# Front of a hybrid encoder kernel: all weight casts issued at once, the first five groups straight into the weight ring, fourteen row tiles loaded together, values two pieces behind scores

## The diff under test

- The weights are laid out on the host as [group, k, 128, 512], and each group is cast by one DMA in pieces of 512 elements (two DMAs of 256-element pieces before, for the gate and the feed-forward input groups).
- The first five groups are cast into the ring slots, not into scratch; they are stored to scratch from there ahead of the first ring load.
- Casts are not paced by use: seven stand ahead of all else, and two more behind each early row tile's rstd on POOL; all 33 are in POOL's list ahead of the first woven stage.
- All fourteen early row tiles have a buffer of their own (in mx, aT, cT, zT, qT, xin, xw) and are loaded without waits; qT is cleared by POOL behind the last tile's scale. The small tables are loaded right behind the tiles; the bias tables (`hload`) wait until the row tile in their place was scaled.
- In the first three attention weaves `pv` runs two pieces behind the score. The first ten transposes are copied out by ACT, not DVE. A few later loads and norms (block 4) stand at other places.

```diff
-        self.cast_upto(4)
+        self.cast_upto(NSLOT + 2)
         self.put("memsets")
         self.put("eload", 0)
+        self.put("ident")
         self.put("gmix")
...
+        for n in range(1, len(EARLY)):
             self.put("eload", n)
+        self.put("consts", ("rbias", "bg16", "cw", "cm", "cvt"))
         kv = self.kv_units((0, 1, 2))
         for n in range(len(EARLY) + 2):
             if n < len(EARLY):
                 self.square("e", *EARLY[n])
+                self.cast_upto(NSLOT + 2 * (n + 2))
             if 1 <= n <= len(EARLY):
                 self.scale("e", *EARLY[n - 1])
-                if n - 1 + 5 < len(EARLY):
-                    self.put("eload", n - 1 + 5)
...
-        self.cap = len(self.wseq)
+        self.cast_upto(len(self.first_use))
+        self.put("clearq")
         for h in range(NH):
             self.put("hload", h)
-        self.put("consts")
...
-        self.weave(self.z_units((0, 1, 2)), self.attn_chunks(1), extras=self.conv_behind_z(1))
+        self.weave(self.z_units((0, 1, 2)), self.attn_chunks(1, behind=2), extras=self.conv_behind_z(1), behind=2)
         self.weave(self.q_units(2), self.trs(3))
-        self.weave(self.kv_units((3,)), self.attn_chunks(2, (0, 1)))
-        self.weave(self.z_units((3,)), self.attn_chunks(2, (2, 3)))
+        self.weave(self.kv_units((3,)), self.attn_chunks(2, (0, 1), behind=2), behind=2)
+        self.weave(self.z_units((3,)), self.attn_chunks(2, (2, 3), behind=2), behind=2)
...
             while ns < len(sides) and (last or at[ns] <= done + 1e-9):
-                if post is not None:
-                    post()
+                while len(posts) >= behind:
+                    posts.pop(0)()
                 pre, post = sides[ns]
                 pre()
+                posts.append(post if post is not None else lambda: None)
                 ns += 1
...
         while self.loaded < min(u - keep + NSLOT, len(self.wseq)):
             li = self.loaded
-            self.cast_upto(self.first_use.index(self.wseq[li]) + 1)
+            if li == NSLOT:
+                for k in range(NSLOT):
+                    self.put("wstore", k, self.wseq[k])
             self.put("wload", li, self.wseq[li])
...
+                    dst = ring[first_groups.index(g)][:, :] if g in first_groups else weight_src(g)
+                    handle.dma_start(out=by_k(dst), in_=weight_in(g)).then_inc(cast_in[g], 16)
+                elif name == "clearq":
+                    pool.wait_ge(scaled, at["scaled", "e", *EARLY[-1]])
+                    handle.memset(qT[:, :, :, :], 0.0).then_inc(q_cleared, 1)
...
                 elif name == "hload":
                     h = a[0]
+                    if stage_after[h] is not None:
+                        sp.wait_ge(scaled, at["scaled", "e", *EARLY[stage_after[h]]])
...
                 elif name == "q":
                     b, hc, t, _ = a
-                    act.wait_ge(cleared, 1)
+                    act.wait_ge(q_cleared, 1)
```

More of the change, by code:

```diff
@@ L106, in __init__ @@
         self.first_use = list(dict.fromkeys(self.wseq))
-        self.use = self.loaded = self.cast = 0
-        self.cap = 1
+        self.use = self.cast = 0
+        self.loaded = NSLOT
         self.group_done = {}
@@ L160, in wnext @@
     def wnext(self, expect, keep=0):
-        early = (4, 5, 6, 8, 8, 11, 11, 12, 12, 13)
         u = self.use
-        self.cast_upto(early[u] if u < len(early) else 14 + (u - len(early)) * 3 // 4)
         assert self.wseq[u] == expect, (self.wseq[u], expect)
-        while self.loaded < min(u - keep + NSLOT, len(self.wseq), self.cap):
+        while self.loaded < min(u - keep + NSLOT, len(self.wseq)):
             li = self.loaded
-            self.cast_upto(self.first_use.index(self.wseq[li]) + 1)
+            if li == NSLOT:
+                for k in range(NSLOT):
+                    self.put("wstore", k, self.wseq[k])
             self.put("wload", li, self.wseq[li])
@@ L192, in later, with weave @@
         self.waiting.append([n, fn])
-    def weave(self, units, sides, lead=0.0, until=1.0, extras=()):
+    def weave(self, units, sides, lead=0.0, until=1.0, extras=(), behind=1):
         total = float(sum(w for w, _ in units))
@@ L198, in weave @@
         extras = sorted(extras, key=lambda x: x[0])
-        done, ns, nx, post = 0.0, 0, 0, None
+        done, ns, nx, posts = 0.0, 0, 0, []
         for w, f in units + [(0, None)]:
@@ L214, in weave @@
                 done += w
-        if post is not None:
+        for post in posts:
             post()
@@ L231, in scale @@
         self.norm_scaled[v] = n
-        if kind == "m" or (kind == "e" and EARLY.index((b, i)) % 5 == 0):
+        if kind == "m" or (kind == "e" and (b, i) == EARLY[0]):
             self.xin_free = n
@@ L354, in bg_units, with attn_chunks @@
         return [(8, lambda c=c: unit(c)) for c in range(4)]
-    def attn_chunks(self, b, tiles=range(4)):
-        sides = []
+    def attn_chunks(self, b, tiles=range(4), behind=1):
+        sides, none = [], (lambda: None, None)
         for i in tiles:
@@ L365, in attn_chunks @@
                 sides.append(self.attn_side(b, i, o, some, every, m == 0, m == len(olist) - 1))
-                if m == 0 and i > 0:
+                if m == behind - 1 and i > 0:
                     sides.append((lambda i=i: self.tr("a", b, i - 1), None))
-        return sides + ([(lambda: None, None), (lambda: self.tr("a", b, 3), None)] if 3 in tiles else [])
+        return sides + ([none] * behind + [(lambda: self.tr("a", b, 3), None)] if 3 in tiles else [])
     def attn_side(self, b, i, o, some, every, first, last):
@@ L504, in pre_extras, with slow_load, slow_norm @@
         return out
-    def pre_slow(self, b, i0):
-        return [(0.02 + 0.5 * k + 0.24 * n, lambda k=k, f=f: f(b, i0 + k))
-                for k in range(2) for n, f in enumerate((self.pre_load, lambda b, i: self.pre_norm(b, i, 6)))]
+    def slow_load(self, at, b, i):
+        return [(at, lambda: self.pre_load(b, i))]
+    def slow_norm(self, at, b, i):
+        return [(at, lambda: self.pre_norm(b, i, 3))]
     def trs(self, b):
@@ L515, in build @@
         NB, NBT = self.NB, self.NBT
-        self.cast_upto(4)
+        self.cast_upto(NSLOT + 2)
         self.put("memsets")
         self.put("eload", 0)
+        self.put("ident")
         self.put("gmix")
-        self.put("eload", 1)
-        self.put("ident")
-        for n in range(2, 5):
+        for n in range(1, len(EARLY)):
             self.put("eload", n)
+        self.put("consts", ("rbias", "bg16", "cw", "cm", "cvt"))
         kv = self.kv_units((0, 1, 2))
@@ L535, in build @@
                 kv.pop(0)[1]()
-        self.cap = len(self.wseq)
+        self.cast_upto(len(self.first_use))
+        self.put("clearq")
         for h in range(NH):
             self.put("hload", h)
-        self.put("consts")
[L540 to L543, removed]
+        self.put("consts", ("gffn", "gfin"))
+        hx = [(0.3 + 0.085 * h, lambda h=h: self.put("head", h)) for h in range(NH)]
+        hx.append((0.95, lambda: self.put("constw")))
         self.weave(kv + self.q_units(1), [], extras=hx)
-        self.weave(self.z_units((0, 1, 2)), self.attn_chunks(1), extras=self.conv_behind_z(1))
+        self.weave(self.z_units((0, 1, 2)), self.attn_chunks(1, behind=2), extras=self.conv_behind_z(1), behind=2)
         self.weave(self.q_units(2), self.trs(3))
-        self.weave(self.kv_units((3,)), self.attn_chunks(2, (0, 1)))
-        self.weave(self.z_units((3,)), self.attn_chunks(2, (2, 3)))
-        self.weave(self.bg_units(1) + self.merge_units(1), [], extras=self.pre_slow(4, 0))
+        self.weave(self.kv_units((3,)), self.attn_chunks(2, (0, 1), behind=2), behind=2)
+        self.weave(self.z_units((3,)), self.attn_chunks(2, (2, 3), behind=2), behind=2)
+        self.weave(self.bg_units(1) + self.merge_units(1), [],
+                   extras=self.slow_load(0.02, 4, 0) + self.slow_norm(0.5, 4, 0) + self.slow_load(0.72, 4, 1))
         self.put("move")
@@ L552, in build @@
         self.weave(self.wout_units(1), [],
-                   extras=self.conv_extras(2) + [(0.3 + 0.23 * i, lambda i=i: self.put("spill", i)) for i in range(4)])
+                   extras=self.conv_extras(2) + self.slow_norm(0.3, 4, 1) + [(0.3 + 0.23 * i, lambda i=i: self.put("spill", i)) for i in range(4)])
         for i in range(4):
@@ L558, in build @@
             if b < NB:
-                self.weave(self.bg_units(b) + self.merge_units(b), [], extras=self.pre_slow(4, 2) if b == 2 else ())
-                self.weave(self.q_units(b + 1) + self.wout_units(b), self.trs(nt))
+                self.weave(self.bg_units(b) + self.merge_units(b), [], extras=() if b > 2 else (
+                    self.slow_load(0.02, 4, 2) + self.slow_norm(0.5, 4, 2) + self.slow_load(0.72, 4, 3)))
+                self.weave(self.q_units(b + 1) + self.wout_units(b), self.trs(nt), lead=0.2 if b == 2 else 0.0,
```

(99 more changed lines are left out.)

## The computation

```python
def mixer(xn, w_in, b_gate, rpb, conv_w, w_attn_branch, w_conv_branch, w_out):
    proj = xn @ w_in                                   # 1024 -> 5120: q k v u bg cg gates
    q, k, v, u, bg, cg, gl = split(proj)
    a = neighbourhood_attention(q, k, v, rpb)          # 8 heads x 64, 8 x 16 window on a grid 64 wide
    c = bg * short_conv(cg * u, conv_w)                # depthwise, width 3
    g_a, g_c = split(sigmoid(gl + b_gate))
    return (g_a * (a @ w_attn_branch) + g_c * (c @ w_conv_branch)) @ w_out

x = x + mixer(rms_norm(x), ...)
x = x + swiglu(rms_norm(x), w_ffn_in, w_ffn_down)      # D_FF 2816
y = rms_norm(x)
```

## The kernel as it stood

| | |
|---|---|
| time, median of 3 runs | 4804.43 us (4801.79 to 4807.7) |
| time of the profiled execution | 4806.97 us |
| its span, slowest core | 4805.3 us |
| PE busy | 4638.0 us, 97% |
| q0, POOL's DMA queue, in 0 to 600 us | 47392 packets, 31.98 MB, 50.2% of the 16 engines |
| PE busy in 0 to 600 us | about 455 us |
| PE busy in 600 to 4805 us | about 4183 us |

### Its profile

One profiled execution on the slowest core, in us unless ns is written; L12 is line 12 of the kernel. 1 busy time (PEld: TensorE's weight loads), 2 busy tenths in 40 slices (PEclk: granted clock), 3 DMA queues, 4 the chain that ended last, 5 costly groups with the idle time before them and its releaser, 6 DMA issues.

```text
span 4805.3 us, 74157 instructions; the slowest of 8 cores (4793.5 to 4805.3 us)
## 1 busy us (share of the span) xinstructions
PE 4638.0 (97%) x26296; PEld 2277.1 (47%) x26296; DVE 2267.9 (47%) x3613; ACT 1364.2 (28%) x2113; POOL 552.0 (11%) x904
## 2 busy tenths in 40 slices
PE   4788999999999999999999999999999999999998
PEld 2343445454444445454545454545444444445443
DVE  4343545454545444444545454545454544445443
ACT  2322323232232323223222232322223222222211
POOL 2001010101111010101010101010101101010200
PEclk8999999999999999999999999999999999999999
DMA  9969954545545454545454545454554545445543
GB/s 205 158 142 212 196 195 146 189 155 176 175 160 171 162 182 158 170 168 181 151 186 148 191 138 188 150 192 149 183 164 170 173 158 181 157 163 172 186 159 128
DMA packets 181668, 815.34 MB, mean 170 GB/s; under 512 B 16320, under 2 KB 63040, under 8 KB 117184
## 3 DMA queue, kind: packets, MB, share of 16 engines
q1 hardware_dynamic: 102528, 664.31, 41.0%
q0 software_dynamic: 78784, 146.29, 13.6%
HBM read 797.43 MB, written 76.02 MB: 182 GB/s over the span
## 4 chain that ended last, share of the span: by engine, by line
PE 92%; DMA 3%; issue 1%; DVE 1%; ACT 1%; SPq 1%; another core or an unknown queue 1%; POOL 0%; DVEq 0%; ACTq 0%; POOLq 0%
PE ps L888 69%; PE ps L986 15%; PE ps L1003 3%; PE ps L1018 2%; PE ps L921 2%; DMA sb_ring<-s_win 1%; DMA sb_xin<-x 1%; DMA sb_xw<-x 1%; SPq L800 0%; ACT sb_pexp L1106 0%; DVE sb_pT L1270 0%; DMA y<-sb_xw 0%; DMA s_x<-sb_xw 0%; DMA sb_ring<-s_wout 0%
## 5 line engine op out<-in xcount | busy, mean ns | idle before, releaser
L888 PE MATMUL ps<-sb_mx,sb_ring 128*128 128x512 bf16 x6688 | 1495.4, 379 | 0.3 <-DVE sb_hT L1246 0.3
L888 PE MATMUL ps<-sb_xnT,sb_ring 128*128 128x512 bf16 (+1 forms) x6112 | 1370.3, 379 | 27.7 <-ACT sb_tmp L1089 21.0
L888 PEld LDWEIGHTS ps<-sb_mx,sb_ring 128*128 128x128 bf16 x6688 | 651.4, 98 | 722.9 <-issue 1.1
L888 PEld LDWEIGHTS ps<-sb_xnT,sb_ring 128*128 128x128 bf16 x6112 | 592.3, 98 | 731.3 <-issue 56.5
L986 PE MATMUL ps<-sb_ring,sb_hT 128*128 128x512 bf16 x3520 | 787.9, 379 | 0.0
L1099 ACT ACTIVATE sb_tmp<-ps 128x512 f32<-128x512 f32 x440 | 262.6, 597 | 948.6 <-PE ps L888 948.3
L986 PEld LDWEIGHTS ps<-sb_ring,sb_hT 128*128 128x128 bf16 x3520 | 340.7, 98 | 381.6 <-issue 1.4
L1240 DVE SCALAR_TENSOR_TENSOR sb_tmp<-sb_tmp,ps 128x512 f32<-128x512 f32 x440 | 302.5, 688 | 458.9 <-ACT sb_tmp L1099 458.3
L1217 DVE SCALAR_TENSOR_TENSOR sb_tmp<-sb_tmp,ps 128x512 f32<-128x512 f32 x320 | 219.6, 687 | 585.0 <-PE ps L888 556.3
L850 POOL TENSOR_SCALAR sb_st<-sb_st 128x1 f32<-128x1 f32 x244 | 54.6, 224 | 3419.7 <-ACT sb_xntm L1052 2629.0
L1089 ACT ACTIVATE sb_tmp<-ps,sb_bg 128x512 f32<-128x512 f32 x320 | 219.5, 687 | 664.8 <-PE ps L888 601.5
(11 more groups left out here) (98 smaller groups left out, 3079.8 us busy)
## 6 DMA issues: line engine op xcount, KB each, us to landing
sb_ring<-s_wfi SPq DMA_DIRECT2D x220, 1024.0 KB, 5.7
sb_ring<-s_win SPq DMA_DIRECT2D x200, 1024.0 KB, 7.6
sb_ring<-s_wfd SPq DMA_DIRECT2D x80, 768.0 KB, 4.3
sb_ring<-s_wfd SPq DMA_DIRECT2D x80, 640.0 KB, 4.0
sb_ring<-s_wbr SPq DMA_DIRECT2D x40, 1024.0 KB, 5.4
sb_ring<-s_wout SPq DMA_DIRECT2D x40, 1024.0 KB, 11.0
y<-sb_xw POOLq DMA_DIRECT2D x76, 512.0 KB, 6.7
sb_xw<-x POOLq DMA_DIRECT2D x72, 512.0 KB, 8.8
```

Source lines behind the costliest of these rows:

```text
L888: ins = handle.matmul(out_ap, l, m, start=(start and k == 0), stop=(stop and k == n - 1), skip_group_check=not (start and stop))
```

## On the chip

Run time went up by 0.85%.

The changed kernel is slower: its ratio to the kernel before is 1.0085, 95% interval 1.006 to 1.0109, some 40 us more. The profiled execution took 4845.75 us (span 4844.2 us) against 4806.97 us (span 4805.3 us). The median of all five runs, 4896.08 us, is not used here: in some runs of this study, of the kernel before too, the cores of one die ran at a lower clock, and the ratios leave those out.

A forecast was written before the change was run, and what follows sets the result against it. PE was taken to bound the kernel from 600 us on, unchanged, with the change acting before that. Terms +66 - 32 - 20 = +14 us, a little more for bias tables, gave 4822 us, range 4735 to 4870.

The forecast's parts named there:

- Direction and mechanism: First 600 us: early tiles' rstd stands behind casts at POOL's full queue of about 16; slower by over 0.2% given 0.53.
- How long the rows were held: Row tiles on POOL: about 17 casts must land first, so the last tile is normed near 26 + 17 x 9 = 180 us.
- the 9 us: Time per cast while POOL's queue is full: 50.2% of 600 us for 33 groups, kept for the longer pieces.
- From the last tile to attention: Clearing qT and the queries wait for the last tile, normed near 180 us; attention starts near 190 us.
- +66: Cost at the front: attention starts near 190 us and not 124, less what PE does not regain.
- Values two pieces behind: First 600 us: hides most of PE's 39.4 us wait for the exponentials' product ahead of the values, -32 us.
- What faster casting frees later: Earlier casts leave DMA free for loads behind 300 us, 18 us idle in 340 to 400; shares -20 with the front.
- What the forecast hoped for at the front: Weight waits at 30 to 50 and 66 to 96 us lose their scratch round trip; part of the -20 us.
- The sum: Whole kernel: +66 - 32 - 20 = +14 us, a little more for waiting bias tables, 4822 us.
- The other outcome that was named: Casts drain in 6 us each or the queue holds more: no loss, about 4745 us; faster by over 0.2% given 0.37.
- Longer pieces did not make casts cheaper: Casts in the first 600 us: pieces twice as long carry the same bytes, so 9 us per cast was kept.

## Review

### Why the prediction was right, and where its terms were off

The cause of the slowdown is that POOL's DMA queue was full while the rows still needed POOL. The changed kernel lists 33 casts ahead of the fourteenth row tile's rstd, the queue held fifteen, and so the tiles were normed at the pace at which casts landed: POOL stood 166.8 us between 22 and 213 us, the last tile was scaled at 212.8 us, and the first score came at 238.4 us, where it came at 123.6 before. With every cast where it was, but the early rstd and the clearing of qT taken off POOL, the first score came at 84.9 us and the kernel took 4756.38 us, against 4845.75 us for the changed kernel and 4806.97 us for the kernel before (profiled runs all three; the first of these kernels does two small operations on DVE for each early rstd and leaves out its power of -0.5). With the rstd and the clearing left on POOL, and only 16 of the 33 casts ahead of them, the first score came at 82.3 us and the lowest run took 4754.22 us.

**Direction and mechanism: right.** The forecast was read from three rows of the kernel before: two casts 14 and 20 us apart on POOL with nothing between them in its list. That was read as a full queue of about 16 casts. In the old order no row waited behind it; the change put the row path there. The wait at the full queue, and all that it held up, came as forecast. In four kernels with these casts the sixteenth went out 0.3 to 0.4 us after the first had landed, though POOL had come to it at times from 14.8 to 23.6 us.

**How long the rows were held: under-sized, 180 us said, 212.8 measured.** The forecast let 17 casts land from 26 us on, at 9 us each. The queue held 15 and not 16, so 18 had to land, but the first had landed by 27.4 us, and 17 were left behind it: this error cost next to nothing. The term that was mis-sized is the 9 us. It is the time that the casts took of the DMA engines (50.2% of 600 us, by 33), as though nothing else used the engines. From the sixteenth at 27.75 us to the last at about 210.9 it was 183 / 17 = 10.8 us from one issue to the next, some 30 us more in all, since other loads and the stores of the first five groups ran on the same engines. Their shares in 28 to 211 us of the changed kernel, POOL's queue and that of SP:

```profile
q0 software_dynamic: 16078, 16.22, 78.7%
q1 hardware_dynamic: 3790, 14.24, 28.5%
```

78.7% of 183 us for 16,078 pieces is 9.2 us for each 1,024 of them, so the 9 us were right as a share of the engines and wrong as a pace. With the row path off POOL, other transfers had 39.2% in 27 to 247 us, and the pace was 12.9 us. The longest gap, 29.86 us, falls where the stores do.

**From the last tile to attention: under-sized, 10 us said, 25.6 measured.** The forecast counted the clearing and the queries. But the copies of the values and eight bias tables, 2.5 us of DVE each, also stand behind the last scale in DVE's list. In the kernel before, two of the tables were made while PE stood waiting for weights, and the others between the copies of values. PE stood 67.9 us in one piece for a copy of values that needed no late row. With only 24 casts ahead of the last tile's rstd the same part took 158.4 - 121.8 = 36.6 us. Together the delay of the first score was +114.8 us, not +66.

**Values two pieces behind: right, slightly under-sized.** -32 us said. Alone, in the kernel before, this part took the time from 4803.82 to 4765.09 us (lowest runs), 39 us less, with PE's wait for the product down from 39.4 to 5.2 us. It is more than the wait removed less the new ones (34.2 - 11.5 = 22.7 us). The rows show one thing more that goes the same way: the granted clock was 0.89 and 0.81 of full speed in 120 to 160 and 160 to 200 us before, and 1.00 in both with the values two behind. How much of the remainder is the clock was not taken apart.

**What faster casting frees later: -20 said, -33.6 measured behind the first output projection, and that is luck.** In the changed kernel PE lost under 2 us from 393 to 600 us at a DMA share of 0.52. But this gain came from the delay: a PE that comes late meets freer DMA engines. In slices of 15 us, DMA first falls below nine tenths at 375 us in the changed kernel, and at 480 us in the one with the row path taken off POOL. Where the first score came at 84.9 us, the stretch behind the first output projection was 43.4 us longer than in the changed kernel (4476.3 against 4432.9), and the one ahead of it 20.7 us: 64.1 of 153.5 us were given back. That 4476.3 is also 9.8 us more than the 4466.5 us of the kernel before, so without the delay there was on balance no gain there. What the forecast hoped for at the front was real, and hidden by the stall: with the row path off POOL the first score came 38.7 us earlier than before (84.9 against 123.6), by all that the change does at the front together. These are rows of PE in the timeline of that kernel, with DMA at a share of 1.04 in 300 to 400 us:

```profile
316.75 5.27 PE L889 MATMUL ps<-sb_xnT,sb_ring 128*128 128x512 bf16 x16 [6.41 <-DMA sb_ring<-s_win]
350.30 5.56 PE L889 MATMUL ps<-sb_xnT,sb_ring 128*128 128x512 bf16 x16 [21.37 <-DMA sb_ring<-s_win]
387.99 7.02 PE L889 MATMUL ps<-sb_ring,sb_mx 128*128 128x512 bf16 x23 [5.34 <-DMA sb_ring<-s_wout]
```

That the remaining casts are what held these ring loads is read from the shares, and not shown: no run had casts left out.

**The sum.** +66 - 32 - 20 = +14 us, and 4822 us in all, was forecast; by the milestones it is +114.8 - 42.3 - 33.6 = +38.9 us, and 4845.75 us. Every term was too small, the cost most of all; the errors partly cancel, one gain came out of the loss itself, and so the time stayed within the range of 4735 to 4870 us. The other outcome that was named, a last tile normed by 100 to 120 us and 4745 us in all, did not come: the casts drained more slowly than assumed, and the queue held fewer.

**Longer pieces did not make casts cheaper: right.** POOL's queue in 0 to 600 us, changed kernel:

```profile
q0 software_dynamic: 31760, 31.98, 48.9%
```

A third fewer packets than before (47392), the same 31.98 MB, and nearly the same time, 48.9% against 50.2% of the 16 engines: 148 ns a packet against 102 (share x 9600 us / packets).

What was left to win: with nothing but the values two pieces behind the kernel before took 4765.09 us, and all of the change with no more than 16 casts ahead took 4754.22 us (lowest runs). So the rest of the change (direct casts into the ring, fourteen loads at once, no pacing) is worth about 10 us without the stall, and costs 80 with it. The 10 us are within what these runs can tell apart: the ratios, 0.9823 and 0.9833, overlap, and by the medians (4766.01 and 4772.87 us) the order is the other way. In that kernel PE waited 52.6 us for weights in 0 to 600 us, as long as in the kernel before (52.3 us), while in the changed kernel it waited for none: once the stall was gone, the ring was late again.

### What to carry to other kernels

Here GpSimd, issuing DMAs, stood when its queue was full, and everything behind them in its list stood too, whatever it was for. Count how many issues stand ahead of an operation on the critical path, and keep that below what the queue holds, or give that operation to an engine that issues none; look for gaps that end in "issue" at an engine with nothing to wait for. And price a delay through every in-order list that it reaches: here it went from POOL to DVE to PE, and stopped units that needed nothing from it.

### What the runs showed of the hardware

- GpSimd's queue held fifteen casts of 1,024 pieces: the sixteenth stood 6.01 us in the changed kernel, 4.00 us with 16 casts ahead of the last tile's rstd and 12.25 us with the row path off POOL, each time till 0.3 to 0.4 us after the first cast had landed (at 27.4, 27.2 and 26.8 us). An issue took some 0.87 us while there was room, and mostly 6 to 30 us with the wait in front of it when there was none. The Trainium skill, "DMA: Bandwidth & Descriptors", section "Issuing engines are not separate DMA queues", calls the time to initiate a DMA usually small beside the DMA itself; the trace agrees while there is room (0.87 us for casts that went 10.8 us apart), and not behind a full queue.
- The time that casts took of the DMA engines went with their bytes: 1 KB pieces took 148 ns each and the mix with half-size pieces 102 ns, for equal megabytes (31.98) and nearly equal totals (48.9% and 50.2% of 600 us).
- The engines' time was shared: casts that took 9.2 us of it for 1,024 pieces went 10.8 us apart beside 28.5% of other transfers, and 12.9 us apart beside 39.2%.
- The granted clock of PE was 0.52, near the lower of its two levels, 1.2 GHz, in the 68 us in which it stood (147 to 215 us), and 0.93, near the upper, 2.4 GHz, in the 23 us of dense work behind that.
